# A two-layer decoder trunk on eight cores: GpSimd chains the norms' squares, the feed-forward head has one chunk less, the first block's loads come later

## The diff under test

The squares' adds move from VectorE's `residual` to a new function on GpSimd, called for both halves after the weight loads of the mixer and attention stages and within the last loads of the feed-forward stage. The head of the feed-forward stage no longer computes the chunk of gate 2 ahead; that pair is now done like all others. In block 0 the loads of masks and taps are issued two chunks earlier, and of the later weight loads only three blocks go out at first; the rest, and the small weights `WX`, follow when the first convolution inputs have arrived.

```diff
# tensor_program, ffn
                 norm_sum(n, 1)
                 chunk("fv", 1, 0)
-                chunk("fg", 2, 0)
                 heads = (("fg", 0), ("fv", 0), ("fg", 1), ("fv", 1))
...
-                chunk("fg", 2, 1)
-                both("fv", 2)
-                for p in range(3, 15):
+                for p in range(2, 15):
                     pair(p)
# vector_program, residual
                 tt(X(oc, s), psum(st, i, oc, s), X(oc, s), ALU.add).then_inc(...)
-                if st == "d0":
-                    return
-                for j in () if oc < 2 else (oc - 1, 7) if oc == 7 else (oc - 1,):
-                    w.wait_ge(*at("xsq", n, s, j))
-                    if j > 1:
-                        w.wait_ge(*at("sadd", n, s, j - 1))
-                    now, before = SQ[(8 * s + j) % 4][:], SQ[(8 * s + j - 1) % 4][:]
-                    tt(now, now, before, ALU.add).then_inc(sems[done("v_norm", "sadd", n, s, j)], 1)
# gpsimd_program
+                if c == 1:
+                    h.dma_start(out=MASKt[:], in_=masks).then_inc(sems["mask"], 16)
+                    h.dma_start(out=TAP[:], in_=taps).then_inc(sems["tap"], 16)
             issued[0] = 2
-            h.dma_start(out=MASKt[:], in_=masks).then_inc(sems["mask"], 16)
-            h.dma_start(out=TAP[:], in_=taps).then_inc(sems["tap"], 16)
+            def add_squares(n, s):
+                for j in range(1, 8):
+                    w.wait_ge(*at("xsq", n, s, j))
+                    w.wait_ge(*(at("sadd", n, s, j - 1) if j > 1 else at("xsq", n, s, 0)))
+                    now, before = SQ[(8 * s + j) % 4][:], SQ[(8 * s + j - 1) % 4][:]
+                    h.tensor_tensor(out=now, in0=now, in1=before, op=ALU.add).then_inc(sems[done("p_norm", "sadd", n, s, j)], 1)
# gpsimd_program, mixer
-                get(i, "agl0", "agl1")
-                w.wait_ge(*(at("H", n, 1, 4) if l == 0 else at("mp", i - 1, 7, 1)))
-                off, ne = BTAB["wx"]
-                h.dma_start(out=WXt[:], in_=wst[l, :, off:off + ne]).then_inc(sems["wx"], 16)
-                get(i, "upb")
+                if i == 0:
+                    load_to(5)
+                else:
+                    get(i, "agl0", "agl1")
+                    small_weights()
+                    get(i, "upb")
...
-                get(i, "m0")
+                if i > 0:
+                    get(i, "m0")
...
+                if i == 0:
+                    get(i, "upb", "m0")
+                    small_weights()
                 get(i, "m1", "m2", "m3", "wo0", "wo1")
+                add_squares(n + 1, 0)
+                add_squares(n + 1, 1)
# gpsimd_program, attn: after its get(...)
+                add_squares(3 * i + 2, 0)
+                add_squares(3 * i + 2, 1)
# gpsimd_program, ffn
                 for p in range(4):
                     load_to(n0 + p + NSLOT)
+                    if p == 0:
+                        add_squares(3 * i + 3, 0)
+                        add_squares(3 * i + 3, 1)
```

More of the change, by code:

```diff
@@ L224 @@
         "v_mix", "v_res", "v_attn", "v_ffn", "v_norm",
-        "p_set", "p_halo"]
+        "p_set", "p_halo", "p_norm"]
 DMA_SEMS = ["vec", "mask", "tap", "wx", "mem0", "mem1"]
@@ L1467, in mixer, with small_weights @@
                 h.tensor_copy(out=CVA[:, :, 0:8], in_=CVHt[:, l * NG * 8:(l + 1) * NG * 8].rearrange("p (g n) -> p g n", g=NG)).then_inc(sems[done("p_halo", "cvh", i)], 1)
-                get(i, "agl0", "agl1")
-                w.wait_ge(*(at("H", n, 1, 4) if l == 0 else at("mp", i - 1, 7, 1)))
-                off, ne = BTAB["wx"]
-                h.dma_start(out=WXt[:], in_=wst[l, :, off:off + ne]).then_inc(sems["wx"], 16)
-                get(i, "upb")
+                def small_weights():
+                    w.wait_ge(*(at("H", n, 1, 4) if l == 0 else at("mp", i - 1, 7, 1)))
+                    off, ne = BTAB["wx"]
+                    h.dma_start(out=WXt[:], in_=wst[l, :, off:off + ne]).then_inc(sems["wx"], 16)
+                if i == 0:
[4 more added lines that the diff above has]
+                    get(i, "upb")
                 for g in range(4):
```

## The program it belongs to

```python
for l in range(2):
    h = rms_norm(x, mix_norm_g[l])
    a, gl, u_pool, g_conv, g_pool = split(h @ w_in[l])          # 1024 -> 3584
    yc = silu(layer_norm(causal_dwconv31(a * sigmoid(gl)))) @ w_conv_out[l]
    yp = grouped(multiscale_pool(u_pool), w_pool_grp[l]) * pool_scale[l]
    x = x + (sigmoid(g_conv) * yc + sigmoid(g_pool) * yp) @ w_out[l]
    x = x + attention(rms_norm(x, xattn_norm_g[l]), rms_norm(mem)) # 4 heads, 256 memory tokens
    up = causal_dwconv3(rms_norm(x, ffn_norm_g[l]) @ w_up[l])   # 1024 -> 2 x 2816
    gate, val = split(up)
    x = x + (gelu(gate) * val) @ w_down[l]
return rms_norm(x, final_norm_g)
# rms_norm(x, g) = x * rsqrt(mean(x * x over 1024 channels) + 1e-6) * g
```

## Baseline

| What | Value |
|---|---|
| Median of three runs | 3886.73 us |
| Profiled execution, its own time | 3886.97 us |
| Span of its slowest core (core 1) | 3885.2 us |
| TensorE (PE) busy | 3768.4 us, 97% |
| VectorE (DVE) busy | 2552.6 us, 66% |
| ScalarE (ACT) busy | 1913.1 us, 49% |
| GpSimd (POOL) busy | 184.5 us, 5% |
| Granted TensorE clock, mean of each core | 0.986 to 0.989 |

### One profiled run, no edit

One profiled execution on the slowest core, in us unless ns is written; L12 is line 12 of the kernel. 1 busy time (PEld: TensorE's weight loads), 2 busy tenths in 40 slices (PEclk: granted clock), 3 DMA queues, 4 the chain that ended last, 5 costly groups with the idle time before them and its releaser, 6 DMA issues.

```text
span 3885.2 us, 55335 instructions; the slowest of 8 cores (3867.2 to 3885.2 us)
## 1 busy us (share of the span) xinstructions
PE 3768.4 (97%) x18176; PEld 1784.5 (46%) x18176; DVE 2552.6 (66%) x3368; ACT 1913.1 (49%) x3795; POOL 184.5 (5%) x385
## 2 busy tenths in 40 slices
PE   7999999999999999999999999999999999999998
PEld 3454444544454445444454544545444444454443
DVE  3648666486666866568566486564866668666767
ACT  3556444564454534555454563445634455354544
POOL 1000010000000000000010000100000000000000
PEclk8999999999999999999999999999999999999999
DMA  8572454724743246234475624536248333352342
GB/s 164 127 147 47 73 101 77 147 45 75 162 135 71 52 71 120 66 60 79 103 147 119 127 55 87 101 68 133 52 83 183 109 60 72 70 115 63 57 77 58
DMA packets 111971, 364.88 MB, mean 94 GB/s; under 512 B 12240, under 2 KB 47312, under 8 KB 85328
## 3 DMA queue, kind: packets, MB, share of 16 engines
q0 software_dynamic: 42624, 275.11, 39.7%
q1 hardware_dynamic: 68496, 85.19, 6.8%
q10 hardware_dynamic: 576, 1.05, 0.1%
HBM read 569.27 MB, written 33.55 MB: 155 GB/s over the span
## 4 chain that ended last, share of the span: by engine, by line
PE 88%; DVE 4%; issue 3%; DMA 2%; ACT 2%; SPq 0%; DVEq 0%; ACTq 0%
PE ps L426 88%; DMA AR<-AR 1%; DVE F L1133 1%; DMA AR<-xT 1%; DVE X L1130 1%; DVE H L1133 1%; ACT AR L810 1%; ACT L810 0%; ACT RS L810 0%; ACT F L810 0%; DVE SQ L1130 0%; SPq L1551 0%; DVE X L1133 0%; ACT H L810 0%; ACT SQ L810 0%
## 5 line engine op out<-in xcount | busy, mean ns | idle before, releaser
L426 PE MATMUL ps<-H,RING 128*128 128x512 bf16 x9728 | 2168.0, 382 | 62.3 <-ACT F L810 55.2
L426 PEld LDWEIGHTS ps<-H,RING 128*128 128x128 bf16 x9728 | 956.7, 98 | 1226.7 <-issue 109.2
L426 PE MATMUL ps<-AR,RING 128*128 128x512 bf16 (+1 forms) x4096 | 871.4, 374 | 0.0
L1133 DVE SCALAR_TENSOR_TENSOR F<-AR,VEC,F 128x1024 f32<-128x1024 bf16 (+1 forms) x552 | 665.6, 1233 | 152.7 <-ACT F L810 152.7
L810 ACT ACTIVATE AR<-ps 128x512 bf16<-128x512 f32 (+2 forms) x944 | 514.0, 584 | 503.8 <-PE ps L426 495.1
L426 PEld LDWEIGHTS ps<-AR,RING 128*128 128x128 bf16 x4096 | 401.9, 98 | 458.5 <-issue 5.5
L1130 DVE TENSOR_TENSOR X<-ps,X 128x512 f32<-128x512 f32 x512 | 343.4, 686 | 332.0 <-PE ps L426 331.5
L810 ACT ACTIVATE SQ<-X 128x512 bf16<-128x512 f32 x384 | 240.8, 629 | 497.5 <-DVE X L1130 491.6
L810 ACT ACTIVATE GB<-F 128x1024 bf16<-128x1024 f32 (+1 forms) x216 | 205.3, 965 | 359.4 <-DVE F L1133 359.3
L810 ACT ACTIVATE GB<-ps 128x512 bf16<-128x512 f32 x240 | 138.5, 601 | 350.0 <-PE ps L426 271.0
L1133 DVE SCALAR_TENSOR_TENSOR H<-X,VEC,RS 128x512 bf16<-128x512 f32 x320 | 221.0, 744 | 115.2 <-ACT RS L810 115.2
(11 more groups left out here) (86 smaller groups left out, 2348.9 us busy)
## 6 DMA issues: line engine op xcount, KB each, us to landing
RING<-wst POOLq DMA_DIRECT2D x166, 1024.0 KB, 10.3
RING<-wst POOLq DMA_DIRECT2D x64, 704.0 KB, 7.0
RING<-wst POOLq DMA_DIRECT2D x32, 768.0 KB, 8.1
AR<-AR SPq DMA_DIRECT2D x256, 64.0 KB, 3.5
X<-xT SPq DMA_DIRECT2D x64, 256.0 KB, 10.7
keep<-AR SPq DMA_DIRECT2D x16, 1024.0 KB, 16.2
yT<-X SPq DMA_DIRECT2D x64, 256.0 KB, 5.5
RING<-keep POOLq DMA_DIRECT2D x16, 1024.0 KB, 5.5
```

What stands on the lines that cost most here:

```text
L426: return h.matmul(ps, lhsT=lhsT, rhs=rhs, start=start, stop=stop)
L1133: return h.scalar_tensor_tensor(out=out, in0=a, scalar=sc, in1=b, op0=op0, op1=op1)
```

## Measured

The edit cost 0.7% of the run time.

With the change the kernel takes 3917.55 us (median; the lowest run 3911.4), 1.007 times the kernel before, 95% interval 1.0041 to 1.01. It is slower by 0.7%, where 3842 us, 1.2% faster, was forecast. Some executions of either kernel ran with a lower clock on one half of the chip; all ratios here leave those out.

What follows compares the result with a forecast made beforehand. TensorE was taken to bound the kernel (3768.4 of 3885.2 us busy). Gains of 46 us from freed banks and 5 from the first block, less 5 for later sums, about 45 us, gave 3842 us, range 3820 to 3873.

Steps and rivals of the forecast that it cites:

- a loss of 5 us over 48 sums: At the norm sums: GpSimd's chain of adds keeps pace but each sum comes a little later, costing 5 us in all.
- a way to end slower: At the 48 sums: GpSimd adds well over 1.8 us beside busy VectorE make each 2 us or more late, about 3930 us.
- The freed bank: Feed-forward head: without the extra chunk TensorE no longer waits 6.87 us for a PSUM bank; 5.7 us each, 46 in all.
- The price of less cover: Feed-forward head, second half's norm: one cover chunk less leaves TensorE 1.2 us idle before the first H tile.
- The adds on GpSimd: Squares' adds: 1.0 to 1.6 us each, under TensorE's 1.74 us per output tile; VectorE loses 140 us off the path.
- The first block: Block 0: holding back its loads takes about 5 of the 8 us spent waiting for small AR<-AR transfers.

## Looking back

### Why the prediction was wrong

**The main cause of the outcome.** The change's adds sit in the same instruction stream that issues the weight loads. At the end of each feed-forward stage three loads of 1 MB waited behind the adds and then left together with `WX` at the head of the next mixer. They filled the DMA engines just when the convolution needed its 64 KB copies. In the seven mixers of blocks 1 to 7 TensorE on the slowest core waited 53.6 us for such copies, where it had waited 0.5 before, and these mixers grew by 77.2 us. The other 24 us fit matmuls at 1.2 GHz behind the waits (granted clock 0.58 behind one of them), but were not measured by themselves. Putting these three load issues between the adds, and nothing else, gave 3845.45 us for 3917.55. Delaying the loads alone in the old kernel made the mixers 80.5 us longer and the kernel 1.0191 times as long.

**The step that failed.** The prediction counted the move to GpSimd as the latency of a chain only: each sum a little late, "a loss of 5 us over 48 sums". It never asked what GpSimd would have done in the meantime. The wait of the weight loads behind the adds was missing from the sum, and at 77 us it was larger than the forecast net gain of 45 (46, as its terms add up). It could have been read from the diff, as in the feed-forward stage the adds stand between the first and the second of four `load_to` calls, and from the timeline, where these loads leave at 519, 524 and 529 us, each a few us after the one before. The prediction did name a way to end slower, at about 3930 us: adds of well over 1.8 us that make every sum 2 us late. The measured 3917.55 us lies near that figure by chance, as the adds took 1.24 us and kept pace.

**The freed bank: right, and too small.** The prediction said that without the extra chunk TensorE would find its next bank evicted, for 5.7 us a stage, 46 us in all. With the chunk alone taken out the eight stages were 62.0 us shorter and the kernel took 3825.23 us. The stall was 6.87 us as read, but in the 4.6 us behind it the granted clock was 0.50, and 11 matmuls stood where 23 fit; that loss of about 2.3 us a stage (half of the 4.6) was not in the sum. The Trainium skill, page "TensorE: Matmul & The Clock Gate", Part 1, describes the same two levels, half rate after idle time and full rate when busy; the trace agrees, with 0.50 behind the stall and 1.00 before it.

**The price of less cover: right.** The prediction gave 1.2 us a stage of waiting for the first H tile, as one chunk less runs ahead of it. With the chunk alone taken out the waits for H tiles rose from 6.4 to 16.2 us, 1.2 a stage. In the whole change the stage looked at has 0.78 us, with the sum itself 0.49 us late.

**The adds on GpSimd: the duration right, the price too low.** One add takes 1241 ns in the mean, inside the estimated 1.0 to 1.6 us, and keeps pace with TensorE's output tiles of 1.74 us. But TensorE's waits for the sums' last add went from 6.3 to 22.3 us, and the distances between the two halves' sums grew by 18.5 us, not 5. With the loads put between the adds the full change is 20 us slower than with the chunk alone taken out (3845.45 against 3825.23). In the traces 19.7 us of that lie between the halves' sums and 4.0 before the first sum, less 4.0 in the feed-forward stages and 1.0 in the mixers. An estimate of the adds' price from these is 15 us; no run moved the adds alone. That VectorE's 140 us of adds give nothing back fits this. The page "GPSIMD Engine Reference" of the Trainium skill, section "Engine selection", puts a two-input elementwise operation at about twice VectorE's time; here the medians are 1153 and 415 ns, 2.8 times, and the measurement decides.

**The first block: the wrong way.** The prediction expected 5 us less, from the copies' waits. These waits went, but the held-back blocks then met the load of the memory tokens, which took 33.8 and 48.9 us to land in place of 5.6 and 6.5, and TensorE stood still for 14.57 us from 130 us on. With this part alone the first norm sum came at 203.1 us for 196.2, in one run; about 2 us of that were a later first weight block. In the whole change it came at 200.7.

### What to carry to other kernels

Before work is given to an idle engine, read what else its instruction stream does: an engine that issues DMAs is not idle while it waits for a free buffer, and whatever waits in front of a DMA issue moves the transfer. Look then at where the moved transfer lands, as a small copy on the critical path pays for a burst of large ones. And price a TensorE stall by its idle time plus the matmuls at 1.2 GHz behind it, which here were a third more.

### What the runs showed of the hardware

- Small transfers issued by one engine wait for large ones issued by another. The 64 KB copies are issued by SyncE, the 1 MB blocks by GpSimd; with the DMA share at 1.02 to 1.03 the copies' median time to land went from 5.5 to 19.7 us, and issuing 16 of them took SyncE 25.06 us for 12.60. The page "DMA: Bandwidth & Descriptors" of the Trainium skill, section "Issuing engines are not separate DMA queues", says that they run on the same 16 engines and interleave; the traces agree.
- GpSimd and VectorE slowed each other only on some operations. Two H applies of VectorE, which read X and the norm's factor from SBUF, took 1.41 us alone and 1.71 us beside adds of GpSimd, and an add beside them took 1.72 us in place of 1.15. VectorE's residual add, with one of its inputs in PSUM, took 686 ns in the mean in both kernels, and 0.68 us in the row beside an add. Rows of the kernel after, first of VectorE's timeline (start, us), then of GpSimd's:

```profile
293.14 1.41 DVE L1130 SCALAR_TENSOR_TENSOR H<-X,VEC,RS 128x512 bf16<-128x512 f32 x2 [2.18 <-ACT RS L807]
...
296.99 1.71 DVE L1130 SCALAR_TENSOR_TENSOR H<-X,VEC,RS 128x512 bf16<-128x512 f32 x2
298.62 0.68 DVE L1127 TENSOR_TENSOR X<-ps,X 128x512 f32<-128x512 f32 x1
```

```profile
291.88 1.15 POOL L1441 TENSOR_TENSOR SQ<-SQ 128x512 bf16<-128x512 bf16 x1 [2.24 <-ACT SQ L807]
296.13 1.35 POOL L1441 TENSOR_TENSOR SQ<-SQ 128x512 bf16<-128x512 bf16 x1 [3.11 <-ACT SQ L807]
298.00 1.72 POOL L1441 TENSOR_TENSOR SQ<-SQ 128x512 bf16<-128x512 bf16 x1 [0.52 <-ACT SQ L807]
```

The Trainium skill, page "SBUF — State Buffer", section "Who interferes with whom", says that a VectorE instruction with two SBUF inputs contends with a GpSimd instruction that reads SBUF, and one with at most one SBUF input, outside its 2-port modes, does not; these rows agree.
